# Reordering the gate matrix in DRAM: groups of eight expert blocks ahead of token blocks

**Profile.** The page is one execution under the profiler, slowest core; times in us unless marked ns, Lnnn a source line. Parts: engine busy times, 40 slices in busy tenths (PEclk is TensorE's granted clock), DMA queues, the critical chain, the costliest instruction groups (busy, mean ns, idle before and its releaser), DMA issues. The chain is left out here.

```text
span 4377.0 us, 50040 instructions
## 1 busy us (share of the span) xinstructions
PE 4093.4 (94%) x17278; PEld 2310.6 (53%) x17278; DVE 2834.8 (65%) x6191; ACT 868.7 (20%) x1479; POOL 638.1 (15%) x548
## 2 busy tenths in 40 slices
PE   7999989899999899999998777998999989999998
PEld 4767655555555555444444555565555545544443
DVE  1676644766679687666645675367778967766663
ACT  3121112122234311000002253211114421100000
POOL 0000000012211132222210000001221222222220
PEclk9999999999999999999999999999999999999999
DMA  4111141199989999999961000116998999999994
GB/s 157 48 47 48 59 155 68 42 346 378 374 304 373 357 384 361 388 398 386 391 260 52 24 1 30 66 49 259 354 340 331 377 349 382 379 394 400 386 391 155
DMA packets 290624, 1099.15 MB, mean 251 GB/s; under 512 B 30576, under 2 KB 130032, under 8 KB 221424
## 3 DMA queue, kind: packets, MB, share of 16 engines
q0 software_dynamic: 74752, 539.00, 31.2%
q1 hardware_dynamic: 140784, 309.99, 20.1%
q10 hardware_dynamic: 74880, 247.50, 14.6%
HBM read 1004.36 MB, written 92.01 MB: 250 GB/s over the span
## 5 line engine op out<-in xcount | busy, mean ns | idle before, releaser
L827 POOL DMA_INDIRECT room_p<-in_uv,ga_eidx_p x512 | 620.4, 1212 | 3068.6 <-DVEq L854 1921.5
L1368 PE MATMUL ex_psF_p<-ex_vst_p,ex_gh_p 128*128 128x512 f32 x1920 | 841.9, 594 | 11.2 <-DVE ex_gh_p L1446 5.5
L933 PE MATMUL sl_psH_p<-eh_spare_p,eh_ust_p 128*128 128x384 f32 x1920 | 638.6, 492 | 23.5 <-PEq L667 23.2
L853 DVE SCALAR_TENSOR_TENSOR ga_acc_p<-room_p,ga_ge_p,ga_acc_p 128x1024 f32<-128x1024 f32 x504 | 625.2, 1282 | 21.5 <-issue 1.3
L839 DVE CUSTOM_DVE_ANT_0 room_p<-room_p,hx_p 128x1024 f32<-128x1024 f32 x512 | 605.9, 1220 | 33.5 <-DMA room_p<-in_uv,ga_eidx_p 18.8
L1368 PEld LDWEIGHTS ex_psF_p<-ex_vst_p,ex_gh_p 128*128 128x128 f32 x1920 | 363.7, 191 | 448.7 <-issue 436.1
L933 PEld LDWEIGHTS sl_psH_p<-eh_spare_p,eh_ust_p 128*128 128x128 f32 x1920 | 364.0, 192 | 275.1 <-issue 37.6
L933 PE MATMUL gt_psH_p<-eh_spare_p,eh_ust_p 128*128 128x384 f32 x1152 | 494.5, 520 | 12.5 <-ACT eh_ge_p L942 9.0
L1368 PE MATMUL ex_psF_p<-eh_ust_p,ex_gh_p 128*128 128x512 f32 x1152 | 499.6, 592 | 0.0
L1368 PEld LDWEIGHTS ex_psF_p<-eh_ust_p,ex_gh_p 128*128 128x128 f32 x1152 | 219.2, 190 | 275.2 <-issue 275.2
L712 PE MATMUL ps_psA_p<-room_p,ps_wst_p 128*128 128x128 f32 (+1 forms) x1024 | 287.1, 440 | 16.3 <-ACTq L150 16.3
(11 more groups left out here) (241 smaller groups left out, 4389.7 us busy)
## 6 DMA issues: line engine op xcount, KB each, us to landing
eh_ust_p<-in_uT SPq DMA_DIRECT2D x256, 512.0 KB, 8.4
ex_vst_p<-in_uv ACTq DMA_DIRECT2D x160, 512.0 KB, 8.1
gates<-gt_gs_p ACTq DMA_DIRECT2D x24, 2048.0 KB, 12.1
ex_gst_p<-gates SPq DMA_DIRECT2D x128, 384.0 KB, 14.9
eh_ust_p<-in_uv ACTq DMA_DIRECT2D x96, 512.0 KB, 8.5
hidden<-eh_ge_p ACTq DMA_DIRECT2D x192, 192.0 KB
ex_est_p<-hidden SPq DMA_DIRECT2D x192, 192.0 KB, 14.0
rec_wst<-in_ada_w SPq DMA_DIRECT2D x48, 512.0 KB, 5.4
```

The lines of the kernel that those rows point to most:

```text
L827: self.nc.gpsimd.indirect_dma_start(self.slot[s % self.RING], None, self.uv, bass.IndirectOffsetOnAxis(self.eidx[:, s:s + 1], 0)).then_inc ...
L853: nc.vector.scalar_tensor_tensor(acc[:], row, self.gw[:, s:s + 1], acc[:], op0=ALU.mult, op1=ALU.add)
L933: last = self.nc.tensor.matmul(self.psH[m % 2][:, 0:TD], self.ust[m % self.RAW][:, k, :], self.h_all[:, k, :], start=(k == 0), stop=(k == ...
L1368: last = nc.tensor.matmul(psF[:, t, x, :], gh[n % 3][:, P * t:P * t + P], vbuf[vslot[n]][:, BANK * x:BANK * x + BANK], start=(n == 0), sto ...
```

**Old kernel.**

| item | value |
|---|---|
| profiled execution, time | 4378.52 us |
| its span | 4377.0 us |
| TensorE busy, share of the span | 4093.4 us, 94% |
| VectorE busy, share of the span | 2834.8 us, 65% |
| ScalarE busy, share of the span | 868.7 us, 20% |
| DMA, mean over the span | 251 GB/s |
| DMA packets; of these under 2 KB | 290624; 130032 |
| gate stores: number, size, median from issue to landing | 24, 2048 KB, 12.1 us |
| the last gate store of layer 1, issue to landing | 14.8 us |
| gate reads: number, size, median from issue to landing | 128, 384 KB, 14.9 us |

**Task.**

```python
def _peer(x, w_q, sub_keys, u, v):
    q = (x @ w_q).reshape(T, PEER_HEADS, 2, PEER_DQ_HALF)
    s = jnp.einsum('thpd,hpnd->thpn', q, sub_keys)
    s1, i1 = lax.top_k(s[:, :, 0], PEER_TOPK)
    s2, i2 = lax.top_k(s[:, :, 1], PEER_TOPK)
    cand = s1[..., :, None] + s2[..., None, :]       # 16 x 16 sums a head
    cidx = i1[..., :, None] * PEER_NKEYS + i2[..., None, :]
    best, pos = lax.top_k(cand, PEER_TOPK)
    eidx = jnp.take_along_axis(cidx, pos, axis=-1)   # 8 heads x 16 experts a token
    gate = jax.nn.softmax(best, axis=-1)
    hb = gelu(jnp.einsum('tkd,td->tk', u[eidx], x))
    return jnp.einsum('tk,tkd->td', gate * hb, v[eidx])
```

**Patch.** The DRAM tensor gets its axes in another order: partition, group of eight expert blocks, block of 32 tokens, block in the group, token. For one partition a slab of 32 tokens, which was one run of 16 KB, is now 16 runs of 1 KB; a read of eight expert blocks over three token blocks, which was three runs of 1 KB, is now one run of 3 KB. Sizes, queues, buffers and waits are as before.

```diff
+J = 8
@@ peer_gates, ScalarE
-                    act.dma_start(gates[:, b], gs[b % 2][:]).then_inc(sv[b % 2], 16)
+                    act.dma_start(gates[:, :, b], gs[b % 2][:].rearrange("p (g j) t -> p g j t", j=J)).then_inc(sv[b % 2], 16)
@@ peer_experts
-    J, TB = 8, 32
+    TB = 32
@@ peer_experts, SyncE
-                sp.dma_start(gst[g % 2][:, b], gates[:, b, J * g:J * g + J, :]).then_inc(g_in[g % 2], 16)
+                sp.dma_start(gst[g % 2][:, b], gates[:, g, b]).then_inc(g_in[g % 2], 16)
@@ allocation
-        gates = nc.dram_tensor("gates", [P, TD // 32, NK, 32], F32, kind="Internal").ap()
+        gates = nc.dram_tensor("gates", [P, NK // J, TD // 32, J, 32], F32, kind="Internal").ap()
```

**Forecast.** The prediction took TensorE to bound the experts stage and the last gate store to delay the end of the gates stage. It summed 4380 + 18 (stores) - 2 (reads) to about 4396 us, range 4377 to 4430 us.

**Outcome.** Change in run time: +0.81%.

The changed kernel took 4414.19 us (median of 4 runs, 4408.32 to 4424.82) against 4379.86 us for the kernel before in the same comparison: a ratio of 1.0081, with a 95% interval of 1.0058 to 1.0105. It is slower by about 34 us. The profiled execution was the slowest of the four, 4424.82 us with a span of 4423.3 us.

What follows compares the result with a forecast made beforehand.

Steps and rivals of the forecast that it cites:

- the term that carried the forecast: End of the gates stage, both layers: a slower last gate store delays the end equally, 14 to 22 us, entered as 18.
- mid stage would absorb the slower store: Middle of the gates stage: a slab about every 22 us and double or triple buffers hide the slower store, no loss.
- stalls only above 25 us: Middle of the gates stage: stalls come on top if a store takes over 25 us; this makes the upper tail.
- The reads: Experts stage, gate matrix reads: longer runs give back about 1 us a layer, 2 us in all, since TensorE sets the pace.
- The estimate that a store slows by half to three quarters: Gate stores in 1 KB packets: the last store, 14.8 us before, loses 7 to 11 us in each layer.

**Why the prediction was right in its range and wrong in its mechanism.**

The prediction was 4396 us in a range of 4377 to 4430, slower with a chance of 0.61; the kernel took 4414.19 us, slower by 34 us, where 16 had been forecast. That the time fell inside the range is luck: the term that carried the forecast measured zero, and the loss came from a place that the prediction had set at nothing.

**The main cause.** With the gate store in 1 KB runs, ScalarE is held at the next transfer that it issues on the same queue. The instruction that issues the hidden store right behind a gate store took up to 7.28 us instead of 0.33, and these holds come to 26 and 31 us in the two gates stages. ScalarE also empties PSUM there and forms the gelus, so TensorE's idle time in the stage rose from 11.4 to 25.8 us, its busy time rose by 2.5 and 4.2 us at a granted clock of 0.97 instead of 0.98 and 0.99, and the stages grew by 17.1 and 18.4 us. At least 21.6 of the 57.1 us of holds did not lengthen the stages, which grew by 35.5 us. With the store issued by SyncE the same layout cost nothing: 4367.53 us, against 4368.06 us for the old layout issued in the same way. With the old layout and the old reads, but stores cut into 1 KB packets by padding, the loss was the whole of it, 4416.71 us against 4380.24. With the hidden stores alone issued later on the same queue, some 8 us after a gate store instead of 1, the stages fell from 259 to 248 and 250 us and the loss from 34 to 20 us.

**The step that failed: mid stage would absorb the slower store.** The prediction looked at the buffers (a slab every 22 us, tiles double and triple buffered) and asked only how long the store takes to land, expecting stalls only above 25 us. The store's median went from 12.1 to 14.6 us and never passed 17.8, and the stage still stalled. (Its slabs came every 20.2 us, not 22: 12 stores from 3314.65 to 3536.78 us in layer 1; 22 us is what the changed kernel took. The sum does not hang on it.) What counted was not the landing but the issuing engine: a transfer in the queue held up the engine that issued the next one, and no buffer of the data stands in between. The sign was in the trace of before: SyncE's issues of gate reads in 1 KB packets lasted up to 6.87 us there and those of hidden reads up to 10.37 us, where the medians are 0.44 and 0.32. In every run with the reads in 1 KB packets the longest issue of a hidden read was 9.5 to 10.4 us, in every run with 3 KB packets 1.2 to 4.2 us. SyncE has nothing to do but issue transfers, and the stretch around them stayed at 1779.3 and 1779.6 us; ScalarE, to which the change brought the small packets, has.

**The term that was given the whole loss: the end of the stage.** The last store was to slow by 7 to 11 us a layer and the stage's end with it. It took 15.5 us for 14.5 in layer 0 and 14.6 for 14.8 in layer 1, and the stretch from the last gate matmul to the first experts matmul went from 27.0 and 26.8 us to 26.3 and 26.5. The term of 18 us was zero; the term put at zero was 35.5 us. Even there a 6.30 us hold stood on ScalarE, but it took the place of a wait for the hidden store's landing, which fell from 12.94 to 7.07 us.

**The reads: right that they give little.** TensorE sets the pace of the experts stage, and 2 us were allowed for the longer reads, 1 us in each layer for a wait that TensorE felt. They gave nothing that can be measured: with the store on SyncE's queue the kernels with and without them agree to 0.5 us. Their landing fell from 14.9 to 12.2 us, and the experts stage did not move: TensorE was busy 200.00 of 200 us before and after, and at its start in layer 0 the wait for a gate read became a wait for ScalarE of the same 5 us, which in layer 1 had stood there before the change, 5.4 us.

**The packets themselves.** ScalarE's queue got 46080 packets more and its engine time rose from 14.6% of 4377.0 us to 15.0% of 4423.3, by about 24 us of 16 engines over both layers, or some 8 ns a packet. The estimate that a store slows by half to three quarters was too much: 12.1 to 14.6 us is a fifth. The Trainium skill, page "DMA: Bandwidth & Descriptors", section "Queues, rings and completion order", says that SyncE and ScalarE each own one row of rings on the same 16 DMA engines. The traces agree that each engine is held by its own queue alone: with the store in 1 KB runs on ScalarE's queue ScalarE's issues in the gates stages took up to 7.28 us and SyncE's at most 0.33, with the store on SyncE's queue SyncE's took up to 8.10 us and ScalarE's at most 0.36.

**What stays open.** The holds go with the number of packets in front: with the store in 128 packets of 16 KB ScalarE's issues of hidden stores took at most 0.64 us in the gates stages, with 1024 of 2 KB at most 0.70 us, with 2048 of 1 KB up to 7.57 us. Why the engine must wait, and from how many packets on, no run shows. With 2 KB runs, and so nearly without holds, the stages were still 8 and 4 us longer than with 16 KB runs; the gate store's own longer issue does not explain it, for with the padded 1 KB packets that issue took 0.38 us instead of 0.52 and the loss was the same. So of the 17 to 18 us a layer, 9 to 11 are shown to be the hold (they came back when the hidden stores were issued later), and the rest is due to the small write packets on ScalarE's queue without being split further. Open too is why the mean granted clock of the stages (1.00 is 2.4 GHz) is 1.00 with the store on SyncE's queue and 0.98 and 0.99 in the kernel before, at the same idle time of TensorE, 11 to 12 us.

**What to carry to other kernels.**

When a layout trades long runs on one side for long runs on the other, count the packets of each issue, and ask which engine issues the next transfer on that queue and what else that engine does. In this kernel a large store in small runs belonged on the queue of an engine that had nothing else to do for some 10 us, and the bottleneck engine's idle time by stage, not the landing time of the store, told what it cost. Look in the profile at the duration of the issuing instructions themselves: they are not counted as busy, and a jump from 0.33 to 7 us stands in no engine's sum.

**What the runs showed that was not expected.**

- A DMA issue can last. Directly behind a 2 MB store in 2048 packets the next issue took up to 7.28 us on ScalarE, 7.57 us with the padded layout and 8.10 us on SyncE; these longest ones came through 8.5 to 8.7 us after the store's issue, before a store has landed in full (14.6 us in the median of the changed kernel). With 1024 packets no issue of a hidden store took over 0.36 us in layer 0's gates stage and 0.70 us in layer 1's, though one behind the last store of layer 0 took 3.28 us.
- Moving the gate store from ScalarE's to SyncE's queue made the kernel before 14 us faster (4368.06 against 4381.78 us) though its packets are of 16 KB: the gates stages went from 242.1 and 240.4 us to 237.4 and 236.8, which is 8 of the 14 us, and the granted clock in them from 0.98 and 0.99 to 1.00. The move also takes the drain that ScalarE did before each store out of its program; which part of it gives the 14 us was not separated.
